# The up bias of the experts as two products of 64 rows, from two halves of a doubled bias table

## What was changed

The table is written twice, at partitions 0 to 63 and 64 to 127, each half with 32 high and 32 remainder rows, and `pick` selects in both. The main bias takes columns 0 to 511 from rows 0 to 63 and columns 512 to 1,023 from rows 64 to 127. The side bias takes rows 0 to 63 alone. The zeroing of `b_tab` and `pick` goes; `b_up` is loaded four times instead of twice; the rounding is one ScalarE instruction instead of three; the remainders move behind the first token parts in VectorE's order.

```diff
@@ sync
-        for half in range(2):
-            sp.dma_start(b_raw[E * half:E * half + E, :], b_up).then_inc(b_loaded, 16)
+        for quarter_no in range(4):
+            sp.dma_start(b_raw[E * quarter_no:E * quarter_no + E, :], b_up).then_inc(b_loaded, 16)
@@ scalar
-        nc.scalar.activation(b_tab[0:E, :], b_raw[0:E, :], ACT.Copy).then_inc(b_hi, 1)
-        nc.scalar.activation(b_top[E:2 * E, :], b_raw[E:2 * E, 0:DFF], ACT.Copy).then_inc(b_hi, 1)
-        se.wait_ge(b_tab_done, 1)
-        nc.scalar.activation(b_top[E:2 * E, :], b_raw[E:2 * E, DFF:2 * DFF], ACT.Copy).then_inc(b_hi, 1)
+        nc.scalar.activation(b_tab[:], b_raw, ACT.Copy).then_inc(b_hi, 1)
@@ vector
-        nc.vector.memset(act[:], 0.0)
-        nc.vector.memset(b_tab[:].bitcast(F32), 0.0)
-        nc.vector.memset(pick[:], 0.0).then_inc(zeroed, 1)
-        dve.wait_ge(zeroed, 1)
-        nc.vector.tensor_copy(pick[0:E, :], ident[0:E, 0:E])
-        nc.vector.tensor_copy(pick[E:2 * E, :], ident[E:2 * E, E:2 * E]).then_inc(pick_done, 1)
-        dve.wait_ge(b_loaded, 32)
+        nc.vector.memset(act[:], 0.0).then_inc(zeroed, 1)
+        for quarter_no in range(4):
+            at = slice(E * quarter_no, E * quarter_no + E)
+            ins = nc.vector.tensor_copy(pick[at, :], ident[at, at])
+        ins.then_inc(pick_done, 1)
+        dve.wait_ge(b_loaded, 64)
...
+        def bias_lows():
+            dve.wait_ge(b_hi, 1)
+            for lows in (slice(E, 2 * E), slice(3 * E, 4 * E)):
+                nc.vector.tensor_tensor(b_tab[lows, :], b_raw[lows, :], b_tab[lows, :].bitcast(F32), ALU.subtract).then_inc(b_tab_done, 1)
...
         for b in range(2):
             x_part(0, b)
+        bias_lows()
         lo(0, G_RAW + RING, RING, 0)
@@ tensor
         def bias(bank, b0, done):
             for c in range(2):
-                ins = nc.tensor.matmul(ps[:, bank + c, :], sel[:], b_tab[:, b0 + 512 * c:b0 + 512 * c + 512], start=False, stop=True)
+                rows = slice(2 * E * c, 2 * E * c + 2 * E)
+                ins = nc.tensor.matmul(ps[:, bank + c, :], sel[rows, :], b_tab[rows, b0 + 512 * c:b0 + 512 * c + 512], start=False, stop=True)
             ins.then_inc(done, 1)
@@ quads (side bias)
-                    ins = nc.tensor.matmul(ps[SIDE * q:SIDE * q + SIDE, S_BANK, c0:c0 + QUAD], sel[:, 0:SIDE].bitcast(F32),
-                                           b_tab[:, b0 + QUAD * q:b0 + QUAD * q + QUAD].bitcast(F32), start=False, stop=True)
+                    ins = nc.tensor.matmul(ps[SIDE * q:SIDE * q + SIDE, S_BANK, c0:c0 + QUAD], sel[0:2 * E, 0:SIDE].bitcast(F32),
+                                           b_tab[0:2 * E, b0 + QUAD * q:b0 + QUAD * q + QUAD].bitcast(F32), start=False, stop=True)
```

More of the change, by code:

```diff
@@ L1170, in experts @@
     b_tab = sb("b_tab", [P, 2 * DFF], F32R)
-    b_top = sb("b_top", [2 * E, DFF], F32R)
     raw_loaded = [sem(f"raw_loaded_e{r}") for r in range(ITEM_SLOTS)]
@@ L1197, in experts @@
     x2_quads = x2_dram.rearrange("t (s n) -> (t s) n", n=QUAD)
-    b_raw = raw[0:2 * E, 10, :]
+    b_raw = raw[:, 10, :]
     G_NO, L_NO, D_NO = 2 * PH_SLOTS, 3 * PH_SLOTS, 4 * PH_SLOTS
@@ L1388, in _ @@
         ins.then_inc(quarter_set, 1)
-        nc.vector.memset(act[:], 0.0)
-        nc.vector.memset(b_tab[:].bitcast(F32), 0.0)
-        nc.vector.memset(pick[:], 0.0).then_inc(zeroed, 1)
-        dve.wait_ge(zeroed, 1)
-        nc.vector.tensor_copy(pick[0:E, :], ident[0:E, 0:E])
-        nc.vector.tensor_copy(pick[E:2 * E, :], ident[E:2 * E, E:2 * E]).then_inc(pick_done, 1)
-        dve.wait_ge(b_loaded, 32)
-        nc.vector.tensor_scalar(b_raw[:, DFF:2 * DFF], b_raw[:, DFF:2 * DFF], 1.0, None, ALU.add).then_inc(b_raised, 1)
[L1397 to L1403, removed]
+        nc.vector.memset(act[:], 0.0).then_inc(zeroed, 1)
[4 more added lines that the diff above has]
+        dve.wait_ge(b_loaded, 64)
+        nc.vector.tensor_scalar(b_raw[:, DFF:2 * DFF], b_raw[:, DFF:2 * DFF], 1.0, None, ALU.add).then_inc(b_raised, 1)
+        def bias_lows():
+            dve.wait_ge(b_hi, 1)
+            for lows in (slice(E, 2 * E), slice(3 * E, 4 * E)):
+                nc.vector.tensor_tensor(b_tab[lows, :], b_raw[lows, :], b_tab[lows, :].bitcast(F32), ALU.subtract).then_inc(b_tab_done, 1)
+            dve.wait_ge(b_tab_done, 2)
+            dve.sem_inc(ds_done, 1)
         last = last_of(dve)
```

## The program it belongs to

```python
def expert_block(args):
    xb, e = args
    u = xb @ w_up[e] + b_up[e]                 # b_up[e] has 2 * 1024 entries: glu | lin
    return clamped_swiglu(u) @ w_down[e] + b_down[e]

def clamped_swiglu(u):
    glu, lin = u[..., :D_FF], u[..., D_FF:]
    glu = jnp.minimum(glu, SWIGLU_LIMIT)
    lin = jnp.clip(lin, -SWIGLU_LIMIT, SWIGLU_LIMIT)
    return glu * jax.nn.sigmoid(SWIGLU_ALPHA * glu) * (lin + 1.0)
```

## Where the time went without the edit

| what | value |
|---|---|
| time, median of 3 runs | 2257.78 us (2257.45 to 2258.13) |
| profiled execution, its own time | 2258.78 us |
| its span in the profile | 2257.1 us |
| TensorE busy over the span | 94% |
| 1000 to 2190 us (1,190 us): TensorE busy | 1180.65 us |
| same stretch: VectorE, ScalarE busy | 947.01 us, 773.00 us |
| same stretch: granted TensorE clock, DMA share | 1.00, 0.92 |
| 850 to 2190 us: longest sum of TensorE's waits, on VectorE's `a_lo` (L1515) | 9.4 us in 16 waits |
| bias products of main tokens (L1543) | 128, median 392 ns each |
| bias products of side tokens (L1555) | 240 instructions, median 379 ns each |

### Profiler output for the unedited kernel

One profiled execution on the slowest core, in us unless ns is written; L12 is line 12 of the kernel. 1 busy time (PEld: TensorE's weight loads), 2 busy tenths in 40 slices (PEclk: granted clock), 3 DMA queues, 4 the chain that ended last, 5 costly groups with the idle time before them and its releaser, 6 DMA issues.

```text
span 2257.1 us, 34705 instructions
## 1 busy us (share of the span) xinstructions
PE 2128.1 (94%) x12245; PEld 1628.7 (72%) x12246; DVE 1498.8 (66%) x1542; ACT 1239.9 (55%) x1415; POOL 589.4 (26%) x584
## 2 busy tenths in 40 slices
PE   5989999998999869999999999999999999999993
PEld 4856888765888537777777777777777777777772
DVE  4554337565334447897767777777888977888973
ACT  3275225347223225775655656666677756767754
POOL 1071000067000142333322223222333333333231
PEclk8999999999999859999999999999999999999996
DMA  8311335420234068999888888888999998999975
GB/s 247 101 31 33 98 107 191 138 71 1 71 94 151 38 245 292 382 370 309 304 291 281 301 304 302 292 290 309 336 376 366 369 311 302 336 323 342 377 265 172
DMA packets 226133, 537.29 MB, mean 238 GB/s; under 512 B 27913, under 2 KB 104874, under 8 KB 226010
## 3 DMA queue, kind: packets, MB, share of 16 engines
q1 hardware_dynamic: 199578, 482.36, 59.7%
q0 software_dynamic: 24784, 52.25, 9.1%
q10 hardware_dynamic: 1712, 1.90, 0.3%
HBM read 496.22 MB, written 38.92 MB: 237 GB/s over the span
## 4 chain that ended last, share of the span: by engine, by line
PE 54%; issue 3%; DVE 3%; ACT 2%; DMA 2%; SPq 0%; ACTq 0%; DVEq 0%; POOLq 0%
PE banks L1532 28%; PE banks L1537 14%; PE banks L1550 7%; PE banks L1515 2%; DVE w_lo_e L1408 2%; ACT w_hi_e L1270 2%; PE banks L1543 1%; PE banks L1520 1%; PE banks L1555 1%; DMA raw_e<-in_w_up 1%; DVE a_lo L1419 1%; DVE raw_e L1500 0%; DMA raw_e<-x_rows 0%; DMA x_rows<-y,entries 0%; DMA x_rows<-glu,entries 0%
## 5 line engine op out<-in xcount | busy, mean ns | idle before, releaser
L1408 DVE TENSOR_TENSOR w_lo_e<-raw_e,w_hi_e 128x2048 fp32r<-128x2048 f32 x384 | 872.6, 2290 | 238.1 <-ACT w_hi_e L1270 238.1
L1270 ACT ACTIVATE w_hi_e<-raw_e 128x2048 fp32r<-128x2048 f32 x384 | 727.5, 1910 | 94.0 <-PE banks L1537 92.6
L1532 PE MATMUL banks<-w_hi_e,x_hi 128*128 128x512 f32 x1024 | 334.3, 408 | 2.3 <-ACT w_hi_e L1270 2.3
L1532 PE MATMUL banks<-w_hi_e,x_lo 128*128 128x512 f32 x1024 | 322.7, 396 | 0.0
L1537 PE MATMUL banks<-w_lo_e,x_hi 128*128 128x512 f32 x1024 | 282.1, 397 | 1.3
L450 DVE TENSOR_TENSOR w_lo_m<-raw_m,w_hi_m 128x2048 fp32r<-128x2048 f32 (+2 forms) x56 | 117.6, 2100 | 230.9 <-ACT w_hi_m L445 230.6
L1537 PEld LDWEIGHTS banks<-w_lo_e,x_hi 128*128 128x128 f32 x1024 | 192.2, 189 | 51.9 <-DVE w_lo_e L1408 8.3
L1532 PEld LDWEIGHTS banks<-w_hi_e,x_lo 128*128 128x128 f32 x1024 | 194.2, 190 | 45.4
L1532 PEld LDWEIGHTS banks<-w_hi_e,x_hi 128*128 128x128 f32 x1024 | 184.4, 190 | 48.6 <-ACT w_hi_e L1270 8.3
L667 PE MATMUL banks<-h_hi,w_hi_m 128*128 128x512 f32 x496 | 195.7, 395 | 18.0 <-DMA bias_rows<-in_pool_scale 12.4
L668 PE MATMUL banks<-h_lo,w_hi_m 128*128 128x512 f32 x496 | 194.3, 392 | 0.0
(11 more groups left out here) (271 smaller groups left out, 3094.3 us busy)
## 6 DMA issues: line engine op xcount, KB each, us to landing
raw_e<-in_w_up SPq DMA_DIRECT2D x256, 1024.0 KB, 10.2
raw_e<-in_w_down SPq DMA_DIRECT2D x128, 1024.0 KB, 11.8
raw_m<-in_w_in SPq DMA_DIRECT2D x34, 512.0 KB, 5.4
raw_m<-in_w_in SPq DMA_DIRECT2D x12, 1024.0 KB, 5.6
raw_m<-in_w_attn_br SPq DMA_DIRECT2D x16, 512.0 KB, 4.1
raw_m<-in_w_out SPq DMA_DIRECT2D x8, 1024.0 KB, 4.9
xs<-in_x SPq DMA_DIRECT2D x12, 512.0 KB, 6.8
raw_m<-in_w_pool_br SPq DMA_DIRECT2D x16, 256.0 KB, 4.5
```

The source lines that it names most:

```text
L1270: nc.scalar.activation(w_hi[:, h, :], raw[:, r, :], ACT.Copy).then_inc(hi_done, 1)
L1408: nc.vector.tensor_tensor(w_lo[:, h, :], raw[:, r, :], w_hi[:, h, :].bitcast(F32), ALU.subtract).then_inc(lo_done, 1)
L1532: nc.tensor.matmul(ps[:, bank + c, :], m[:, 2 * s + i, :], whi[:, i, 512 * c:512 * c + 512], start=s == 0 and i == 0 and which == 0, stop= ...
```

## Forecast, written ahead of the run

The prediction took TensorE to bound the experts. Pairs (7.4 us), side bias (4.5 us) and a later start (about 1 us) were summed to about +12 us at most, taken as +10 us: likeliest 2268 us, range 2253 to 2273 us.

## Timing with the edit

Change in run time: +0.49%.

The change makes the kernel slower: 2269.01 us (median of 5, 2268.22 to 2270.55) against 2257.74 us before (median of 5, 2257.15 to 2258.13), ratio 1.0049 with a 95% interval of 1.0038 to 1.006, so 11.3 us more. The profiled execution took 2268.48 us, its span is 2266.8 us.

A forecast was written before the change was run, and what follows sets the result against it.

The forecast's parts named there:

- TensorE bounds the experts, so its losses reach the end nearly whole: Experts, 1000 to 2190 us: TensorE busy 1180.65 of 1,190 us, longest waits 9.4 us, so gains or losses reach the end.
- Two products of 64 rows from different halves run side by side: Main bias pair, judged from the score block: about 0.21 us of streaming for 512 columns instead of 0.43 us.
- a score instruction of 256 columns takes 0.21 us by itself: Score block: four instructions in turn would take 0.85 us, yet the next block starts after 0.63 us.
- A change of shape costs on entry and on exit: Main bias pair: 0.21 + 0.20, plus 0.10 on entry and 0.10 in its successor, 0.61 us.
- 49 pairs pay that, 7.4 us: Main bias: of 64 pairs, those not followed by side products lose 0.15 us each, 7.4 us.
- pairs in front of side products pay nothing: Main bias: at 15 of 64 pairs the change of shape was already paid before.
- The side bias pays 0.15 us at 30 places, 4.5 us: Side bias within the 32-column products: going from 128 to 64 rows costs about 0.15 us, 30 times, 4.5 us.
- The longer load of the bias delays the start by about 1 us: Kernel start: two more bias loads ahead of the third weight slot, whose landing ends ScalarE's wait, cost about 1 us.
- The sum: Whole kernel: about +12 us at most, taken as +10 us.
- some entries might hide: Entries into the changed shape: some may hide, the reason for taking +10 us instead of +12 us at most.
- The strongest way to the other side: Bias pairs: array keeps streaming when only rows split, saving 0.17 us x 64 = 11 us; 0.14 faster by over 0.2%.

## Review

### Why the prediction was right, and which of its terms were off

The main cause of the measured 11.3 us is the change of tile shape, and it acts at two places. A bias pair of 64-row products between full-height products costs 0.15 to 0.17 us more than the full-height pair, although its halves run side by side; a side bias of 64 rows behind side products of 128 rows costs 0.13 us more. The first alone (with the table and the start of the change) made the kernel 7.4 us slower, the second alone 3.8 us. With the shape put back to full height, and the doubled table and its longer loading kept, the kernel took 2258.67 us against 2257.42 us; that is no difference within its interval.

- *TensorE bounds the experts, so its losses reach the end nearly whole.* Right. Its longest sum of waits, on VectorE's `a_lo`, was 9.4 us before and 9.2 us after, and it was busy for 1180.65 and 1180.39 of 1,190 us. At the changed places it lost 10.4 us, and the stretch from the first to the last main bias grew by 10.0 us.
- *Two products of 64 rows from different halves run side by side.* Right. With both products of a pair taken from the same half, the kernel took 2284.74 us instead of 2269.01 us, and the pair 0.66 instead of 0.43 us to what follows. That a score instruction of 256 columns takes 0.21 us by itself has no row beside it, but the side products bear it out: 16 in turn take 3.47 us, 0.22 us each. The Trainium skill, "TensorE: Matmul & The Clock Gate", Part 3 (packing small matmuls), says that tiles in different row groups run concurrently, at a span of one product plus about 4 ns for each further one; the trace agrees, with two products of 498 ns (median) in a pair of 0.50 us.
- *A change of shape costs on entry and on exit; a new pair is 0.61 us, 0.15 us more than before.* Right as a size where full-height products follow. In the place read above it is 0.07 us on entry (1.00 instead of 0.93 us from the remainder products; 0.08 us in the median of the 17), 0.43 us for the pair instead of 0.46 us, and 0.11 us in its successor (0.57 instead of 0.46 us), together 2.00 instead of 1.85 us; the median over all 17 is 2.01 instead of 1.84 us, 0.17 us more. The weight load tells why: it no longer starts 0.23 us ahead, under the running product, but with its own product. The Trainium skill, "TensorEngine Tiling (Array Packing)", Key Properties, says that changing the tiling mode, not just the tile, drains TensorE; the trace agrees nearly: the load starts 0.08 us before the modelled end of the products in front, where without a change of shape it starts as soon as the last of them does.
- *49 pairs pay that, 7.4 us.* Too large. 32 of them are followed by transposes and lose 0.12 us: there leaving the shape costs 0.06 us (the four transposes last 0.66 instead of 0.60 us) and not 0.11 us. The 17 others lose 0.17 us. By the traces that is 3.9 + 2.8 = 6.7 us. Why leaving costs less ahead of transposes wasn't tested. The changed main pair alone lengthened the stretch from the first to the last main bias by 5.5 us. That pairs in front of side products pay nothing was right in the net (1.45 against 1.48 us): the entry costs 0.10 us there too, and the way from the pair to the side products is 0.11 us shorter in the median.
- *The side bias pays 0.15 us at 30 places, 4.5 us.* Right in kind, a little large: with this part done alone the kernel took 2261.21 against 2257.42 us, 3.8 us or 0.13 us a place, and 4.1 us by the trace.
- *The longer load of the bias delays the start by about 1 us.* Right by the traces. The third weight slot came 0.9 us later, and from the issue of the first bias load to the first main bias it was 0.7 us more in the changed kernel, 0.1 us of it entry, and 0.9 us more in the kernel with this start and the old shape. The latter's time was +1.3 us, which its interval (-1.4 to +3.2 us) doesn't tell from nothing, so the size rests on the traces. In one more trace, of the kernel with both products from the same half, the start was 2.4 us longer, so it scatters.
- *The sum.* It says 12 us at most, but its terms, 7.4, 4.5 and 1 us, add up to 12.9 us. It took 10 us because some entries might hide, and 11.3 us was measured. No entry hid: it cost 0.08 to 0.11 us in the median at all four kinds of place. Instead the terms were together about 2 us too large, so it was luck that the discount came near. The stretch from the first to the last main pair and the start make 10.0 + 0.6 = 10.6 us, and the rest of 0.7 us is less than the spread of the runs.
- *The strongest way to the other side, an array that streams on when only the row split changes, with 2248 us.* It fell twice, at the side bias (128x32 to 64x32) and at the main pair (128x128 to 64x128), and at both nothing but the rows changes. The gain from streaming side by side is there, and larger than the 0.17 us it was put at, 0.23 us a pair, but the changes of shape cost 0.38 to 0.40 us. (64 x 0.17 us off 2257.8 us is 2247 us; it is 2248 us only with the later start added.)

The spans of the two profiled executions differ by only 9.7 us, since the end of one ran at the lower of the clock's two levels, 1.2 instead of 2.4 GHz. TensorE stood idle there for 1.41 and 1.63 us in both kernels; then the granted clock was 0.50 in the kernel before and 1.00 in the changed one. The kernel before, then the changed one:

```profile
2205.00:2210.00 5.00, 4.50 (x12) 3.64 (x13) 2.84 (x3) 3.78 (x5) 1.57 (x1) 0.50 0.00 0
```

```profile
2215.00:2220.00 5.00, 3.39 (x14) 2.28 (x14) 2.89 (x2) 3.74 (x6) 0.96 (x1) 1.00 0.00 0
```

From the last main bias pair to the last four remainder products it is 38.17 us before and 37.32 us after. Whether the change has a part in that is open, with one trace of each kernel: with the doubled table and all products of full height the end ran slow too (four remainder products last 1.86 us there), and so did part of it with the changed main pair alone, while it ran at full clock with the changed side bias alone (1.20 us) and with both products from the same half.

### What to carry to other kernels

Splitting a short contraction over row halves does not pay for one pair between full-height products: two products of 512 columns save 0.23 us side by side and lose 0.38 us by changing the shape there and back. From these two figures the estimate is that two such pairs in a row would about break even or gain a little; no run tried it. Next to a block that changes the shape anyway a pair is free but gains next to nothing, as the one ahead of the side products did (1.45 instead of 1.48 us). When TensorE is the limit and its busy share doesn't move, compare the distances between starts and where the weight loads lie; busy time doesn't show such a loss.

### What the runs showed of the hardware that was not expected

- A change of rows alone costs on entry what a change of columns alone does. From 128x32 to 64x32 it is 3.59 instead of 3.47 us from the side products to their bias; from a 128x128 pair to the 128x32 side products it is 0.56 us (848.87 to 849.43 us in the kernel before) where full-height products follow after 0.46 us. Where the shape changes back behind the side bias anyway, only the entry is paid again: 0.13 us a place by the time.
- The load that doesn't go ahead is seen in two ways: with the new shape it starts together with its product, and that product's record is longer (498 instead of 392 ns on entry, 0.73 instead of 0.62 us for the pair on exit). How much of the 0.38 us is emptying and how much the open load wasn't separated by a run; by the rows, the wait ahead of the record is about 0.10 us on entry, and the open load adds about 0.10 us on each side.
- Leaving the 64-row shape costs 0.11 us ahead of products of 512 columns (0.57 instead of 0.46 us to the next pair) and 0.06 us ahead of transposes of 128 columns (0.66 instead of 0.60 us for the four).
- The kernel's end ran at 1.2 GHz in one trace and at 2.4 GHz in another after the same idle times of 1.41 and 1.63 us, which moved a profiled span by 0.85 us (38.17 against 37.32 us).
